# A chunked delta-rule scan: large products split into quadrant products, and two moves between engines

## The chip, the cores and the metric

The kernel runs on one core of one Trainium2 chip. The metric is the device time of one execution in microseconds (us), from the first to the last instruction of the program with what lies around it. Engines are named as in the profile: PE (TensorE, with its weight loads shown apart as PEld), DVE (VectorE), ACT (ScalarE), POOL (GpSimd) and SP (SyncE, which issues the DMA transfers). Each engine runs its own list of instructions in the order in which the program was written; engines wait for each other by semaphores alone.

## The reference

The model is two blocks in a row on a sequence of 2048 tokens of width 1024. The change touches one part of the first block: the gated delta rule, 4 heads of 128, once forward and once backward over the sequence. For each direction and head:

```
decay = exp(where(incl, g[i] - g[j], -inf))              # g: running sum of the gates in a chunk
m     = where(strict, (k*beta) @ k.T * decay, 0)         # key Gram matrix with decays
t_inv = inverse of (I + m)                               # unit lower triangular
per chunk, in order:
  v_new = t_inv @ (v*beta) - (t_inv @ (k*beta*exp(g))) @ state
  o     = (q*exp(g)) @ state + (q @ k.T * decay) @ v_new
  state = state * exp(g_last) + (k*exp(g_last - g)).T @ v_new
```

Around it stand the projections, a convolution, windowed attention with sinks, an output projection, and the whole second block. None of these is changed.

## The kernel before

The kernel is a row of stages, each a block of its own; the scan is `delta_scan` (L905 to L1555). It works on tiles of 128 tokens, 16 of them, one per step, and all 16 steps are written out one after the other. Both directions (d = 0 and 1) go through each step together, one from the front of the sequence and one from its end. In step i the kernel does two things side by side: it inverts I + m for the tile of step i + 1, and it runs the recurrence of step i. It also prepares the decays of step i + 2.

**The inversion** goes by levels: from the inverses of blocks of 1 (then 2, 4, 8, 16, 32) it makes those of blocks twice as large. A level n is a product `level_y` (L1399, y = neg_m times the odd columns of u), a copy on DVE under a mask (`fill`, L1156, into z), a product `level_u` (L1413, tt times z), a copy on ACT (`copy_u`, L1290, back into u) and on DVE a transpose of u (`turn`, L1148 for d = 0, L1151 in two halves for d = 1, into tt), which the next `level_u` reads. A level product is 16 matmuls of the program: 4 heads, 2 directions, 2 halves of 64 tokens, each 64x64 by 64x32. The level of 64 is done by smaller products: `last_y` (L1426, with a transpose by the identity on L1433), a copy on DVE (`last_level`, L1162, into yx), and `last_x` (L1445).

**The recurrence** has five large products per direction, each 4 matmuls of 128x128 by 128x128, one per head: `state_keys` (L1454, keys by state, into bank 2), `query_state` (L1478, into bank 1), `new_values` (L1463, the inverse by vd, bank 2), `key_values` (L1470, bank 2) and `query_new` (L1485, added to bank 1). Of each direction's four PSUM banks, bank 0 holds the levels and bank 3 the decays' row and the transposes of L1433. On DVE `state_term` (L1170, four operations, one per head) makes vd out of the first product, and `next_state` (L1178, four as well) makes the new state out of the fourth. ACT copies v_new and o out of PSUM (L1308, L1313).

**The decays** begin with `row` (L1384): PE transposes a column of running sums, broadcast to 128x128, so that each row holds all sums. ACT makes from it the decays `dec` (L1263, L1270) and `erow` (L1273). DVE multiplies the key Gram matrix kk with dec (`lower_decay`, L1125), and ACT multiplies that with minus beta (`lower_beta`, L1278) into neg_m. `first_level` (L1131) and `first_turn` (L1139, L1142) on DVE start the next inversion from it. POOL makes `intra` (L1093), `gate_q` (L1086), `gate_k` (L1081) and `gate_v` (L1076), two directions each, out of the packed tile `pk`. SP loads pk (L1027, two loads of 1.3 MB per step), kk, the gates, and stores o (L1046).

**Order.** In `step` of PE one large product of one direction stands between each two level products: ys(0), row, us(0), state_keys(0), ys(1), state_keys(1), us(1), query_state(0), and so on to query_new. A matmul on f32 tiles is shown by the trace as two matmuls, and each with a weight load of its own. The orders of DVE, ACT and POOL are written out by hand in their own `step` functions.

Of the kernel before, what the change touches and what calls it, by code (L numbers as in the profile page):

```python
# [35 lines left out]
P = 128  # L36
# [29 lines left out]
START = 1  # L66
# [838 lines left out]
def delta_scan(nc, consts, z_masks, t1_masks, pack, gates, o, warm):  # L905
# [9 lines left out]
    with Ctx(nc, "ds", USED) as c:  # L915
# [63 lines left out]
        stored = c.sems("stored", 2)  # L979
        block = c.open_block()  # L980
# [92 lines left out]
        def _(pool):  # L1073
# [21 lines left out]

            def step(j, b, more):
                i = 2 * j + b
                if more:
                    for d in D:
                        intra(i + 1, j + b, 1 - b, d)  # L1100
                    for d in D:
                        gate_q(i + 1, 1 - b, d)
                    for d in D:
                        gate_k(i + 1, j + b, 1 - b, d)
                    for d in D:
                        gate_v(i + 1, 1 - b, d)
# [15 lines left out]
        def _(dve):  # L1122
# [60 lines left out]
            def step(j, b, more):  # L1183
# [72 lines left out]
        def _(act):  # L1256
# [58 lines left out]
            def step(j, b, more):  # L1315
# [21 lines left out]
                if more > 1:  # L1337
                    lower_beta(i + 2, b, 0)
# [3 lines left out]
                if more > 1:  # L1342
                    lower_beta(i + 2, b, 1)
# [36 lines left out]
        def _(pe):  # L1380
            def row(i, d):
                pe.wait_ge(early_in[d], 32 * i + 32 + START)
                for h in range(4):
                    mm = nc.tensor.transpose(ps[d][:, 3, cols[h]], ga[d][:, G_CUM, h:h + 1].to_broadcast([P, P]),  # L1384
                                             ident[:])
                mm.then_inc(row_done[d], 1)
# [63 lines left out]
            def state_keys(i, u, b, d):  # L1450
                pe.wait_ge(pack_in[d][b], 16 * u + 16 + START)
                pe.wait_ge(state_done[d], i + START)
                for h in range(4):
                    mm = nc.tensor.matmul(ps[d][:, 2, cols[h]], pk[d][b][:, h // 2, part(d, "k_fm"), cols[h % 2]],  # L1454
                                          state[d][:, h, :], start=True, stop=True)
                mm.then_inc(ks_done[d], 1)

            def new_values(i, d):
                pe.wait_ge(uf_copied[d], i + 1 + START)
                pe.wait_ge(x_copied[d], i + 1 + START)  # L1460
                pe.wait_ge(vd_done[d], i + 1 + START)
                for h in range(4):
                    mm = nc.tensor.matmul(ps[d][:, 2, cols[h]], uf[d][:, h, :], vd[d][:, h, :], start=True, stop=True)  # L1463
                mm.then_inc(vnew_done[d], 1)

            def key_values(i, b, d):
                pe.wait_ge(gated[d], 2 * i + 2 + START)
                pe.wait_ge(vnew_copied[d], i + 1 + START)
                for h in range(4):
                    mm = nc.tensor.matmul(ps[d][:, 2, cols[h]], kdec[d][b][:, h, :], vnew[d][:, h, :], start=True,  # L1470
                                          stop=True)
                mm.then_inc(kv_done[d], 1)

            def query_state(i, b, d):
                pe.wait_ge(gated[d], 2 * i + 2 + START)
                pe.wait_ge(o_copied[d], i + START)
                for h in range(4):
# [2179 lines left out]
```

## Time and profile before

| | |
|---|---|
| three runs | 3189.27, 3190.91, 3197.0 us; median 3190.91 us |
| profiled execution | span 3193.7 us from its first to its last instruction, 56404 instructions |
| busy share of the span | PE 94%, PEld 76%, DVE 56%, ACT 41%, POOL 17% |
| 15 of the 16 steps of the scan | 336.81 us (787.11 to 1123.92) |
| mean granted PE clock over the span | 0.966 of full speed |

The profiled execution is a run of its own; its span is a little above the median of the three runs. The page gives shares over the whole span, and the stages before and after the scan, 787.11 us and 2069.78 us of the span, are most of it, so what limits the scan has to be read from the scan's own stretch. "PEclk" in a row is the clock that PE was granted, as a share of full speed. "issue" is time in which an engine stood still without waiting for anything that the profile shows.

### The profile page before, as it was taken

Reading aid. Unit: us, or ns where it says so; the run is one execution under the profiler, and the core shown is the slowest. Engines: PE = TensorE matmul, PEld = TensorE weight load, DVE = VectorE, ACT = ScalarE, POOL = GpSimd, SP = SyncE. Lnnn points to the kernel's source line nnn. Section 1 sums busy time; section 2 is a strip of 40 time slices with the busy share of each in tenths; the row PEclk is TensorE's granted clock in tenths of the full one; section 3 lists DMA queues with packets and bytes.
Section 4 is the critical chain, followed back from the end, with each engine's and each line's share of the span. In section 5 each row is a group of like instructions: output and inputs, shape, how many; then the busy total and the mean of one; then the engine's idle time right before and its main releaser. Section 6 shows DMA issues by size and latency. Waiting matters only on the chain. (4 is left out here: it accounts for less than half of the span.)

```text
span 3193.7 us, 56404 instructions
## 1 busy us (share of the span) xinstructions
PE 2994.3 (94%) x21251; PEld 2424.3 (76%) x21272; DVE 1786.1 (56%) x3260; ACT 1294.1 (41%) x2704; POOL 551.9 (17%) x475
## 2 busy tenths in 40 slices
PE   7998999897999989899689999999999999989898
PEld 6886998775888856578468888878888757768687
DVE  5755443074776746655565785565775455544333
ACT  5222433154565558611433323433323277720132
POOL 0000000062343400032022322342333100000000
PEclk9999999998999989999899999999999989999999
DMA  4222775243454433255633223443223262143543
GB/s 140 79 79 79 249 263 181 69 145 135 171 179 151 142 104 101 79 188 188 215 110 106 80 67 106 142 164 106 70 70 115 96 205 97 35 177 151 205 145 118
DMA packets 287604, 423.38 MB, mean 133 GB/s; under 512 B 41472, under 2 KB 178688, under 8 KB 281600
## 3 DMA queue, kind: packets, MB, share of 16 engines
q1 hardware_dynamic: 238880, 383.87, 35.5%
q10 hardware_dynamic: 48480, 36.18, 3.6%
q8 instruction: 161, 2.64, 0.3%
q14 instruction: 83, 0.68, 0.1%
HBM read 270.56 MB, written 149.42 MB: 132 GB/s over the span
## 5 line engine op out<-in xcount | busy, mean ns | idle before, releaser
L114 PE MATMUL pj_pp<-h_hi,pj_whi 128*128 128x512 f32 x1152 | 450.2, 391 | 3.7 <-POOL h_lo L3086 3.7
L115 PE MATMUL pj_pp<-h_lo,pj_whi 128*128 128x512 f32 x1152 | 449.2, 390 | 0.0
L116 PE MATMUL pj_pp<-h_hi,pj_wlo 128*128 128x512 f32 x1152 | 449.2, 390 | 0.0
L114 PEld LDWEIGHTS pj_pp<-h_hi,pj_whi 128*128 128x128 f32 x1152 | 217.0, 188 | 49.2 <-issue 4.5
L2913 ACT CAST pj_whi<-w_raw 128x512 fp32r<-128x512 f32 x192 | 119.1, 622 | 326.7 <-PE pj_pp L116 318.1
L116 PEld LDWEIGHTS pj_pp<-h_hi,pj_wlo 128*128 128x128 f32 x1152 | 216.9, 188 | 45.2
L115 PEld LDWEIGHTS pj_pp<-h_lo,pj_whi 128*128 128x128 f32 x1152 | 217.0, 188 | 44.7
L2977 DVE TENSOR_TENSOR pj_wlo<-w_raw,pj_whi 128x512 fp32r<-128x512 f32 x192 | 160.0, 834 | 11.9 <-ACT pj_whi L2913 8.9
L114 PE MATMUL np_pp<-h_hi,np_whi 128*128 128x512 f32 x384 | 150.4, 392 | 0.0
L115 PE MATMUL np_pp<-h_lo,np_whi 128*128 128x512 f32 x384 | 149.9, 390 | 0.0
L116 PE MATMUL np_pp<-h_hi,np_wlo 128*128 128x512 f32 x384 | 149.8, 390 | 0.0
L2131 DVE CUSTOM_DVE_ANT_0 ca_neg<-ca_s,ca_bias 128x640 f32<-128x640 f32 (+4 forms) x128 | 89.9, 739 | 105.4 <-PE ca_s L2013 104.6
L3106 POOL TENSOR_TENSOR w_raw<-w_raw,pj_t 128x512 f32<-128x512 f32 x48 | 62.7, 1307 | 438.9 <-DVE pj_wlo L2977 438.9
L2913 ACT CAST pj_whi<-pj_t 128x512 fp32r<-128x512 f32 x96 | 59.6, 621 | 173.1 <-PE pj_pp L116 151.6
L1669 POOL TENSOR_TENSOR gr_sw<-gr_tab,gr_wrow 128x64 f32<-128x64 f32 x32 | 15.8, 523 | 639.4 <-DMA gr_ident<-in_consts 639.4
L345 DVE SCALAR_TENSOR_TENSOR np_acc<-np_pre,np_taps,np_acc 128x2048 f32<-128x2048 f32 (+3 forms) x60 | 115.5, 1925 | 2.1
L114 PE MATMUL mo_pp<-ahead_whi,mo_mhi 128*128 128x512 f32 x256 | 103.1, 403 | 0.5 <-DVE mo_mlo L2416 0.5
L2200 ACT COPY ca_prt<-ca_t 128x640 f32<-128x640 f32 (+4 forms) x128 | 80.1, 626 | 55.8 <-PE ca_t L2024 55.4
L115 PE MATMUL mo_pp<-ahead_wlo,mo_mhi 128*128 128x512 f32 x256 | 101.7, 397 | 0.0
L116 PE MATMUL mo_pp<-ahead_whi,mo_mlo 128*128 128x512 f32 x256 | 101.5, 397 | 0.0
L114 PE MATMUL fo_pp<-fo_whi,fo_mhi 128*128 128x512 f32 x256 | 99.7, 389 | 0.2 <-DVE fo_wlo L3439 0.2
L115 PE MATMUL fo_pp<-fo_wlo,fo_mhi 128*128 128x512 f32 x256 | 99.6, 389 | 0.0
(406 smaller groups left out, 7244.1 us busy)
## 6 DMA issues: line engine op xcount, KB each, us to landing
w_raw<-in_w_second SPq DMA_DIRECT2D x192, 256.0 KB, 2.9
ds_pk<-scratch_pack SPq DMA_DIRECT2D x32, 1280.0 KB, 7.5
scratch_pack<-rp_out SPq DMA_DIRECT2D x32, 512.0 KB, 2.7
scratch_sig_fm<-pj_ob SPq DMA_DIRECT2D x64, 256.0 KB, 2.1
mb_sg<-scratch_sig_fm SPq DMA_DIRECT2D x16, 1024.0 KB, 7.0
rp_fm<-scratch_qkv_fm SPq DMA_DIRECT2D x96, 128.0 KB, 2.8
scratch_qkv_fm<-np_acc SPq DMA_DIRECT2D x11, 1024.0 KB, 4.8
np_acc<-in_x SPq DMA_DIRECT2D x16, 512.0 KB, 4.1
```

What stands on the lines that cost most here:

```text
L114: nc.tensor.matmul(out, ah, bh, start=(first and i == 0), stop=False)
L115: nc.tensor.matmul(out, ah, bl, start=False, stop=False)
L116: mm = nc.tensor.matmul(out, al, bh, start=False, stop=(last and i == n - 1))
L345: nc.vector.scalar_tensor_tensor(out=acc[s][:, at], in0=pre[s][:, at.start + t:at.stop + t], scalar=taps[:, n, t:t + 1], in1=acc[s][:, at] ...
L1669: ins = nc.gpsimd.tensor_tensor(sw[s][:, :, k, a:a + HH], tab[s][:, 1, :, a:a + HH], wrow[:, k, b:b + HH].unsqueeze(1).to_broadcast([P, 2, ...
L2131: nc.vector.tensor_tensor_reduce(neg[g][:, 0:n * P], s_ps[g][:, 0:n * P], bias_of(bias, h)[:, b0:b0 + n * P], -scale, sink[:, 1, h:h + 1] ...
L2200: nc.scalar.copy(prt[m % 2][g][:, 0:n * P], t_ps[:, 0:n * P]).then_inc(pt_copied[g], 1)
L2913: nc.scalar.copy(whi[i], raw_of[i]).then_inc(hi_ready[i], 1)
L2977: nc.vector.tensor_tensor(wlo[i], raw_of[i], whi[i].bitcast(F32), ALU.subtract).then_inc(lo_ready[i], 1)
L3106: nc.gpsimd.tensor_tensor(raw[1][0], raw[1][0], t2[:], ALU.subtract).then_inc(t4_ready, 1)
```

## The change

Every large product is cut into quadrants. Before, one matmul of 128x128 by 128x128 made one head of one direction. Now a helper, `crossed`, makes the same with four matmuls of 64 rows by 64 columns of weights: contraction half r by output half g. It is called twice for each product. In the first call ("turn" 0) direction 0 contracts its first half of the rows and direction 1 its second half, for all heads; in the second call (turn 1) the halves are exchanged, and the result is added in PSUM. So each call handles both directions, and the order in `step` now has a half product of both directions where a whole product of one direction stood. The second call waits for a semaphore that the first call's last matmul raises (row_half, ks_half, ...). `row` is made in the same way, by 64x64 matmuls against the identity instead of transposes, in two calls on either side of ys(0).

`lower_decay` goes from DVE to POOL, where each direction stands ahead of that direction's `gate_v`. It now also waits for yx_done of an earlier step. On DVE `state_term` of direction 0 stands ahead of the fills of level 1 and that of direction 1 right behind them, and `next_state` of direction 1 stands in the same step behind that of direction 0, instead of behind the next step's fills(0). On ACT both `lower_beta` stand together behind copies(3).

```diff
+            def lower_decay(i, b, d):
+                pool.wait_ge(yx_done[d], i - 1 + START)
+                pool.wait_ge(decay_done[d], i + 1 + START)
+                nc.gpsimd.tensor_tensor(neg_m[d][b][:], heads(kk[d][:]), dec[d][:], ALU.mult).then_inc(mk_done[d], 1)
...
+                if more > 1:
+                    lower_decay(i + 2, b, 0)
+                if more:
+                    gate_v(i + 1, 1 - b, 0)
+                if more > 1:
+                    lower_decay(i + 2, b, 1)
+                if more:
+                    gate_v(i + 1, 1 - b, 1)
...
                 fills(0)
-                if i > 0:
-                    next_state(i - 1, 1 - b, 1)
                 turns(1)
+                state_term(i, b, 0)
                 fills(1)
-                state_term(i, b, 0)
+                state_term(i, b, 1)
                 turns(2)
                 fills(2)
-                state_term(i, b, 1)
-                if more > 1:
-                    lower_decay(i + 2, b, 0)
                 turns(3)
                 fills(3)
-                if more > 1:
-                    lower_decay(i + 2, b, 1)
                 turns(4)
                 fills(4)
+                next_state(i, b, 0)
                 if more > 1:
                     first_level(i + 2, b, 0)
                     first_turn(i + 2, b, 0)
-                next_state(i, b, 0)
+                next_state(i, b, 1)
...
-            def row(i, d):
-                pe.wait_ge(early_in[d], 32 * i + 32 + START)
+            def row(i, turn):
+                if turn == 0:
+                    for d in D:
+                        pe.wait_ge(early_in[d], 32 * i + 32 + START)
+                else:
+                    pe.wait_ge(row_half, i + 1 + START)
                 for h in range(4):
-                    mm = nc.tensor.transpose(ps[d][:, 3, cols[h]], ga[d][:, G_CUM, h:h + 1].to_broadcast([P, P]),
-                                             ident[:])
-                mm.then_inc(row_done[d], 1)
+                    for d in D:
+                        r = at_half[d ^ turn]
+                        for g in B:
+                            mm = nc.tensor.matmul(ps[d][at_half[g], 3, h * P + r.start:h * P + r.stop],
+                                                  ga[d][r, G_CUM, h:h + 1].to_broadcast([HP, HP]), ident[r, r],
+                                                  start=True, stop=True)
+                        if turn and h == 3:
+                            mm.then_inc(row_done[d], 1)
+                if turn == 0:
+                    mm.then_inc(row_half, 1)
+
+            def crossed(turn, i, half, bank, left, right, first, last, done=None, at=range(4)):
+
+                if turn:
+                    pe.wait_ge(half, i + 1 + START)
+                for h in at:
+                    for d in D:
+                        r = at_half[d ^ turn]
+                        for g in B:
+                            mm = nc.tensor.matmul(ps[d][at_half[g], bank, cols[h]], left(d, h)[r, at_half[g]],
+                                                  right(d, h)[r], start=(first and turn == 0 and h == 0),
+                                                  stop=(last and turn == 1 and h == 3), skip_group_check=True)
+                        if done and turn and h == 3:
+                            mm.then_inc(done[d], 1)
+                if turn == 0:
+                    mm.then_inc(half, 1)
...
+            def new_values(i, turn):
+                if turn == 0:
+                    for d in D:
+                        pe.wait_ge(uf_copied[d], i + 1 + START)
+                        pe.wait_ge(x_copied[d], i + 1 + START)
+                        pe.wait_ge(vd_done[d], i + 1 + START)
+                crossed(turn, i, nv_half, 2, lambda d, h: uf[d][:, h, :], lambda d, h: vd[d][:, h, :], True, True, vnew_done)
...
-                ys(0)
                 if more > 1:
                     for d in D:
                         pe.wait_ge(t_copied[d], i + 1 + START)
-                        row(i + 2, d)
+                    row(i + 2, 0)
+                ys(0)
+                if more > 1:
+                    row(i + 2, 1)
+                state_keys(i, j, b, 0)
                 us(0)
-                state_keys(i, j, b, 0)
+                state_keys(i, j, b, 1)
                 ys(1)
-                state_keys(i, j, b, 1)
+                query_state(i, b, 0)
                 us(1)
-                query_state(i, b, 0)
+                query_state(i, b, 1, range(2))
                 ys(2)
-                query_state(i, b, 1)
+                new_values(i, 0)
                 us(2)
-                new_values(i, 0)
+                new_values(i, 1)
                 ys(3)
-                new_values(i, 1)
+                query_state(i, b, 1, range(2, 4))
                 us(3)
                 key_values(i, b, 0)
                 ys(4)
                 key_values(i, b, 1)
                 us(4)
-                query_new(i, b, 0, range(4))
+                query_new(i, b, 0)
                 if more:
                     last_y(i + 1, 1 - b)
-                query_new(i, b, 1, range(2))
+                query_new(i, b, 1)
                 if more:
                     last_x(i + 1)
-                query_new(i, b, 1, range(2, 4))
```

The PE instructions from the start of a step, before and after. The names are those of the program, x16 counts the program's matmuls. This is the kernel before, from ys(0) of a step on:

```order
L1399 MATMUL ds_ps<-ds_u,ds_neg_m 64x32 x16
L1384 MATMUL ds_ps<-ds_ident,ds_ga 128x128 x8
L1413 MATMUL ds_ps<-ds_z,ds_t 64x32 x16
L1454 MATMUL ds_ps<-ds_state,ds_pk 128x128 x4
L1399 MATMUL ds_ps<-ds_u,ds_neg_m 64x32 x16
L1454 MATMUL ds_ps<-ds_state,ds_pk 128x128 x4
L1413 MATMUL ds_ps<-ds_z,ds_tt 64x32 x16
L1478 MATMUL ds_ps<-ds_state,ds_qg 128x128 x4
```

And this is the changed kernel, whose L1398 is `row`, L1414 the matmul of `crossed`, L1433 `level_y` and L1447 `level_u`:

```order
L1398 MATMUL ds_ps<-ds_ident,ds_ga 64x64 x16
L1433 MATMUL ds_ps<-ds_u,ds_neg_m 64x32 x16
L1398 MATMUL ds_ps<-ds_ident,ds_ga 64x64 x16
L1414 MATMUL ds_ps<-ds_state,ds_pk 64x128 x16
L1447 MATMUL ds_ps<-ds_z,ds_t 64x32 x16
L1414 MATMUL ds_ps<-ds_state,ds_pk 64x128 x16
L1433 MATMUL ds_ps<-ds_u,ds_neg_m 64x32 x16
L1414 MATMUL ds_ps<-ds_state,ds_qg 64x128 x16
L1447 MATMUL ds_ps<-ds_z,ds_tt 64x32 x16
L1414 MATMUL ds_ps<-ds_state,ds_qg 64x128 x8
```

Where 4 matmuls of 128x128 stood between two levels there are now 16 of 64x128, `row` has 32 matmuls instead of 8, and the products come one place earlier: state_keys now stands ahead of us(0).

The DVE instructions from the end of one step into the next, in the kernel before: the start of the inversion for d = 0 (t is the tile t1), next_state(0), yx, the start for d = 1, and then the next step's fills(0), next_state(1), turns(1), fills(1) and state_term(0):

```order
L1131 COPY_PREDICATED ds_t<-ds_tmask,ds_neg_m 64x128 x2
L1139 STREAM_TRANSPOSE ds_u<-ds_t 128x256
L1178 SCALAR_TENSOR_TENSOR ds_state<-ds_state,ds_gb,ds_ps 128x128 x4
L1162 COPY ds_yx<-ds_ps 64x256 x2
L1131 COPY_PREDICATED ds_t<-ds_tmask,ds_neg_m 64x128 x2
L1142 STREAM_TRANSPOSE ds_u<-ds_t 64x256 x2
L1156 COPY_PREDICATED ds_z<-ds_zmask,ds_ps 128x128 x2
L1178 SCALAR_TENSOR_TENSOR ds_state<-ds_state,ds_gb,ds_ps 128x128 x4
L1148 STREAM_TRANSPOSE ds_tt<-ds_u 128x256
L1151 STREAM_TRANSPOSE ds_tt<-ds_u 64x256 x2
L1156 COPY_PREDICATED ds_z<-ds_zmask,ds_ps 128x128 x2
L1170 SCALAR_TENSOR_TENSOR ds_vd<-ds_ps,ds_gb,ds_vb 128x128 x4
```

The same place in the changed kernel, where L1191 is next_state, L1169 a fill and L1183 state_term:

```order
L1191 SCALAR_TENSOR_TENSOR ds_state<-ds_state,ds_gb,ds_ps 128x128 x4
L1144 COPY_PREDICATED ds_t<-ds_tmask,ds_neg_m 64x128 x2
L1152 STREAM_TRANSPOSE ds_u<-ds_t 128x256
L1191 SCALAR_TENSOR_TENSOR ds_state<-ds_state,ds_gb,ds_ps 128x128 x4
L1175 COPY ds_yx<-ds_ps 64x256 x2
L1144 COPY_PREDICATED ds_t<-ds_tmask,ds_neg_m 64x128 x2
L1155 STREAM_TRANSPOSE ds_u<-ds_t 64x256 x2
L1169 COPY_PREDICATED ds_z<-ds_zmask,ds_ps 128x128 x2
L1161 STREAM_TRANSPOSE ds_tt<-ds_u 128x256
L1164 STREAM_TRANSPOSE ds_tt<-ds_u 64x256 x2
L1183 SCALAR_TENSOR_TENSOR ds_vd<-ds_ps,ds_gb,ds_vb 128x128 x4
L1169 COPY_PREDICATED ds_z<-ds_zmask,ds_ps 128x128 x2
```

next_state(1) has moved from behind the fills(0) to ahead of the copies of yx, and state_term(0) from behind the fills(1) to ahead of them.

## Rows read from the trace of the kernel before

**Rows 1.** The page's first line.
```profile
span 3193.7 us, 56404 instructions
```

**Rows 2.** Stretches: from:to, length; PE, PEld, DVE, ACT, POOL busy; PEclk, DMA, GB/s.
```profile
787.11:1123.92 336.81, 316.60 (x6841) 281.55 (x6840) 248.38 (x730) 202.09 (x609) 134.51 (x114) 0.95 0.45 155
```

**Rows 3.** PE timeline: start, length, instructions, [idle before, releaser].
```profile
904.38 0.67 PE L1399 MATMUL ds_ps<-ds_u,ds_neg_m 64*64 64x32 f32 x32 [0.50 <-DVE ds_u L1142]
...
909.37 0.67 PE L1413 MATMUL ds_ps<-ds_z,ds_tt 64*64 64x32 f32 x32
909.97 1.16 PE L1478 MATMUL ds_ps<-ds_state,ds_qg 128*128 128x128 f32 x8
911.06 0.67 PE L1399 MATMUL ds_ps<-ds_u,ds_neg_m 64*64 64x32 f32 x32
...
912.75 0.67 PE L1413 MATMUL ds_ps<-ds_z,ds_tt 64*64 64x32 f32 x32
```

**Rows 4.** DVE timeline around the same levels.
```profile
903.23 0.90 DVE L1142 STREAM_TRANSPOSE ds_u<-ds_t 64x256 f32<-64x256 f32 x2
...
910.37 0.45 DVE L1148 STREAM_TRANSPOSE ds_tt<-ds_u 128x256 f32<-128x256 f32 x1 [0.44 <-ACT ds_u L1290]
910.85 0.89 DVE L1151 STREAM_TRANSPOSE ds_tt<-ds_u 64x256 f32<-64x256 f32 x2
911.77 0.50 DVE L1156 COPY_PREDICATED ds_z<-ds_zmask,ds_ps 128x128 f32<-128x128 int32 x2
912.17 1.12 DVE L1170 SCALAR_TENSOR_TENSOR ds_vd<-ds_ps,ds_gb,ds_vb 128x128 f32<-128x128 f32 x4
```

**Rows 5.** Waits of PE, 787.11:1123.92: us in all, times, longest.
```profile
PE ds_ps L1413 <- issue: 4.4, 3, 2.0
PE ds_ps L1399 <- issue: 4.2, 4, 1.9
PE ds_ps L1463 <- issue: 2.2, 2, 1.3
PE ds_ps L1470 <- issue: 1.2, 1, 1.2
```

**Rows 6.** DMA queues, 787.11:1123.92: packets, MB, share.
```profile
q8 instruction: 55, 0.90, 1.1%
```

**Rows 7.** PE timeline, three restarts.
```profile
824.56 0.85 PE L1399 MATMUL ds_ps<-ds_u,ds_neg_m 64*64 64x32 f32 x19 [1.80 <-issue]
...
980.84 0.60 PE L1463 MATMUL ds_ps<-ds_vd,ds_uf 128*128 128x128 f32 x4 [0.90 <-issue]
...
1075.20 0.31 PE L1413 MATMUL ds_ps<-ds_z,ds_tt 64*64 64x32 f32 x5 [1.55 <-issue]
```

**Rows 8.** DMA queues, 822.0:822.2.
```profile
q8 instruction: 1, 0.02, 30.0%
```

**Rows 9.** DMA queues, 1072.7:1072.85.
```profile
q8 instruction: 1, 0.02, 42.7%
```

**Rows 10.** DMA queues, 826.9:827.05.
```profile
q8 instruction: 1, 0.02, 38.8%
```

**Rows 11.** DMA queues, 1077.2:1077.3.
```profile
q8 instruction: 1, 0.02, 58.0%
```

**Rows 12.** DMA queues, 982.1:982.3.
```profile
q8 instruction: 1, 0.02, 40.8%
```

**Rows 13.** The stretch behind the restart at 824.56, columns as in rows 2.
```profile
824.57:838.22 13.65, 13.65 (x179) 12.44 (x179) 5.82 (x17) 3.21 (x10) 1.27 (x1) 0.50 0.18 51
```

**Rows 14.** DMA queues, 911.1:914.6.
```profile
q1 hardware_dynamic: 278, 1.35, 97.0%
```

**Rows 15.** PE timeline of the last step.
```profile
1126.11 1.95 PE L1454 MATMUL ds_ps<-ds_state,ds_pk 128*128 128x128 f32 x16
1127.90 1.95 PE L1478 MATMUL ds_ps<-ds_state,ds_qg 128*128 128x128 f32 x16
```

**Rows 16.** Groups by line, POOL: busy, mean ns of one, idle before.
```profile
L1093 POOL TENSOR_TENSOR ds_a_t<-ds_pk,ds_dec 128x512 f32<-128x512 f32 x28 | 35.6, 1271 | 147.7 <-PE ds_ps L1485 147.7
```

More of the change, by code:

```diff
@@ L979, in delta_scan @@
         stored = c.sems("stored", 2)
+        row_half, ks_half, qs_half, nv_half, kv_half, qn_half = [
+            c.sem(f"{n}_half") for n in ("row", "ks", "qs", "nv", "kv", "qn")]
         block = c.open_block()
@@ L1104, in step @@
                         gate_k(i + 1, j + b, 1 - b, d)
-                    for d in D:
-                        gate_v(i + 1, 1 - b, d)
+                if more > 1:
[6 more added lines that the diff above has]
+                    gate_v(i + 1, 1 - b, 1)
             for d in D:
@@ L1336, in step @@
                 copies(2)
-                if more > 1:
-                    lower_beta(i + 2, b, 0)
                 for d in D:
@@ L1342, in step @@
                 if more > 1:
-                    lower_beta(i + 2, b, 1)
+                    for d in D:
+                        lower_beta(i + 2, b, d)
                 copies(4)
@@ L1448, in last_x @@
                             mm.then_inc(x_done[d], 1)
[L1450 to L1477, printed above, removed]
-                    nc.tensor.matmul(ps[d][:, 1, cols[h]], qg[d][b][:, h, :], state[d][:, h, :], start=(h == 0),
-                                     stop=False, skip_group_check=True)
@@ L1481, in query_new, with state_keys @@
-            def query_new(i, b, d, at):
-                pe.wait_ge(a_ready[d], i + 1 + START)
-                pe.wait_ge(vnew_copied[d], i + 1 + START)
-                for h in at:
-                    mm = nc.tensor.matmul(ps[d][:, 1, cols[h]], a_t[d][b][:, h, :], vnew[d][:, h, :], start=False,
-                                          stop=(h == 3), skip_group_check=True)
-                    if h == 3:
-                        mm.then_inc(o_done[d], 1)
+            def state_keys(i, u, b, turn):
+                if turn == 0:
+                    for d in D:
+                        pe.wait_ge(pack_in[d][b], 16 * u + 16 + START)
+                        pe.wait_ge(state_done[d], i + START)
+                crossed(turn, i, ks_half, 2, lambda d, h: pk[d][b][:, h // 2, part(d, "k_fm"), cols[h % 2]],
+                        lambda d, h: state[d][:, h, :], True, True, ks_done)
@@ new lines, in query_state, with query_new @@
+            def query_state(i, b, turn, at=range(4)):
+                if turn == 0:
+                    for d in D:
+                        pe.wait_ge(gated[d], 2 * i + 2 + START)
+                        pe.wait_ge(o_copied[d], i + START)
+                crossed(turn, i, qs_half, 1, lambda d, h: qg[d][b][:, h, :], lambda d, h: state[d][:, h, :], True, False,
+                        at=at)
+            def query_new(i, b, turn):
+                if turn == 0:
+                    for d in D:
+                        pe.wait_ge(a_ready[d], i + 1 + START)
+                        pe.wait_ge(vnew_copied[d], i + 1 + START)
+                crossed(turn, i, qn_half, 1, lambda d, h: a_t[d][b][:, h, :], lambda d, h: vnew[d][:, h, :], False, True, o_done)
@@ L1533, in _ @@
             pe.wait_ge(ident_in, 16 + START)
-            for d in D:
-                row(0, d)
+            row(0, 0)
+            row(0, 1)
             keep_warm(nc, spare[0], warm, 22)
@@ L1544, in _ @@
                         pe.wait_ge(erow_done[d], 1 + START)
-                        row(1, d)
+                    row(1, 0)
+                    row(1, 1)
                 else:
```

8 lines of the change are left out of this document (added).

## Prediction

> **What bounds the kernel now.** I read the views in this order: the page for the span, one table of stretches for the scan, the timeline of PE and then of DVE inside one step, the waits of PE, and last the DMA queues in narrow stretches. The stages follow each other on one core, and the change touches the scan alone, so what the scan gains or loses goes into the span of 3193.7 us [rows 1]. That span is 2.8 us over the median of the runs, 3190.9; I work out a difference and add it to the median.
>
> From the first to the last step's copies of yx (L1162) the scan takes 336.81 us for 15 of its 16 steps, 22.45 us each, with PE busy 316.60 us of it, DVE 248.38 and POOL 134.51 [rows 2]. So PE looks like the bound. Two things speak against reading it so simply.
>
> First, the loop from one u product to the next. L1413 starts at 909.37 and again at 912.75 [rows 3]. Between them ACT copies u, DVE transposes it from 910.37 on, and the fills of z, which stand behind the transposes in DVE's queue, run from 911.77 to 912.27 [rows 4]. PE starts about 0.25 us after such a DVE end: the transpose L1142 ends at 903.23 + 0.90 = 904.13 [rows 4] and PE goes on at 904.38 [rows 3]. So the loop could close at 912.52, and PE, busy with the product between, is only 0.23 us later. A faster PE gains 0.23 us per level, no more.
>
> Second, PE's instructions themselves. PE waits 4.4 + 4.2 + 2.2 + 1.2 = 12.0 us, ten times, for "issue", that is for no semaphore [rows 5]. In the same 336.81 us queue 8 fetched 55 pieces of 16 KB [rows 6] while PE ran 6841 matmuls and 6840 weight loads [rows 2]: 249 of them per fetch. Eight of these waits are longer than 0.7 us; each ends 2.3 to 2.55 us after a fetch started, 2.44 in the mean, and the next fetch starts 1.4 to 2.5 us after PE goes on, 2.1 in the mean. The first and the last of the eight, and the one with the shortest gap behind: PE goes on at 824.56, 1075.20 and 980.84 [rows 7]. The fetches ahead of the first two start within 822.0:822.2 [rows 8] and 1072.7:1072.85 [rows 9], those behind the three within 826.9:827.05 [rows 10], 1077.2:1077.3 [rows 11] and 982.1:982.3 [rows 12]. The gap behind is a time and not a number of instructions: at 824.57 the granted clock has fallen to 0.50, PE runs 358 instructions in 13.65 us [rows 13], so some 62 in that gap of 2.4 us, while behind 1075.20, at 41 per us as in [rows 2], some 84 fit into 2.05 us. I read this as one piece of 249 recorded instructions being fetched while the one before runs, never two ahead: a piece cannot take less than 2.1 + 2.44 = 4.55 us. Today a piece lasts 336.81 / 55 = 6.1 us and hides that, except when the fetch stands behind the loads of ds_pk: over 911.1:914.6 queue 1 holds 97% of the DMA engines [rows 14], and queue 8 is not listed.
>
> The Trainium skill ("Runtime: NRT & Kernel Launch", section "Instruction fetch mechanics") says that an engine fetches the next 16 KiB page of 256 instructions while it runs the current one, and that crossing a page is mostly hidden; the rows agree with the first half, not with the second, by 12.0 us of waits [rows 5]. The same section gives PE room for eight pages; if PE fetched that far ahead, fetching would pace nothing, and the time would be that of rival A.
>
> **The change part by part.**
> - Instructions. The ten products of a step are 8 matmuls each on the chip (4 heads, each in two passes), 80 in all, each with its weight load: 160 instructions. Now each head has four quadrant matmuls per direction, so 320 matmuls and 320 loads: 640. The row product goes from 16 instructions to 128. The rest (ten level products of 64, three small ones of 32) stays at 736. A step has 912 before (13681 / 15, rows 2) and 1504 after: 1504 / 249 = 6.05 pieces instead of 3.67.
> - A half product on PE. Sixteen full products in a row, with no change of form between, take 1127.90 - 1126.11 = 1.79 us [rows 15], 0.112 each. A half product is 8 such rounds of 128 columns if its four quadrants run side by side: 0.9 us. The level rows show four quadrants side by side for 32 columns (32 matmuls in 909.97 - 909.37 = 0.60 us, 19 ns each, rows 3); for 128 columns nothing shows it, so the bounds are 0.9 and 32 x 0.112 = 3.6 us, and I take 0.9 with the level rows. Two halves for both directions then cost what two full products cost. What goes away is the change of form: a product between two levels takes 911.06 - 909.97 = 1.09 us [rows 3] against 0.90 in a row, 0.19 more, ten times a step and some three times around the small products: 2.5 us of PE per step.
> - lower_decay leaves DVE for POOL. A product of that size with dec takes POOL 1271 ns [rows 16], so 2.5 us more on POOL per step, and somewhat less off DVE. POOL is idle for 60% of the stretch [rows 2]. Behind the added wait for decay_done stands only gate_v, whose vb is needed a step later. I cost both at nothing; if POOL came late with the next a_t, a few tenths per step.
> - state_term(0) now stands in front of fills(1) on DVE: 1.12 us [rows 4] inside one of the level loops. next_state(1) moves from behind fills(0), where DVE would have waited for ACT, into DVE's chain between the last level of one step and the first of the next: another 1.1 us, four operations of the same kind and size as state_term. Against these stand 4 x 0.23 us of the level loops and some 0.4 us of shorter PE pieces in that chain. Net + 0.9 us per step.
> - The waits for the halves (row_half, ks_half and so on) let PE wait for its own first half. A level product of up to 0.60 us lies between, against a delay of about 0.25 us: between nothing and 0.1 us each, ten per step; I take nothing.
>
> **The sum.** By fetches a step takes 6.05 x 4.55 = 27.5 us. One fetch per step meets the loads of ds_pk; they hold it for between 0 and the 3.5 us of [rows 14], say 2. That is 29.5, and I take 30, because waits of the loops that fall into a piece which is already long add to it. It is over the 22.45 + 0.9 = 23.35 us that the loops alone would give, so fetching sets the pace. (30 - 22.45) x 15 = 113 us; the last step, 2.6 pieces against the 9 us that its products take now, adds 3, and the last but one, which has no row, saves 2. 3190.9 + 114 = 3305 us. With the shortest of both gaps, 1.4 + 2.3 = 3.7 us, a step is 22.4 + 2 = 24.4 and the kernel 3223 us; with the longest, 2.5 + 2.55, and the whole 3.5 us, 34.1 a step, + 175 + 1, 3367 us.
>
> **The rivals.**
> - A: fetching keeps up when more is asked of it. Then the loops decide: + 0.9 us x 15 = + 14, 3205 us. For it: today a piece is asked for every 6.1 us, so no row shows the limit in steady running. Against it: all eight waits end with a fetch, and a reserve of a second piece would have bridged them.
> - B, the other side: PE is the bound, as its 316.60 of 336.81 us [rows 2] have it, and the 2.5 us of form changes per step come off, 15 x 2.5 = 38: 3153 us. It decides if fetches cost no more than now and DVE's loop has over 0.5 us of slack per level. Against it: 912.52 against 912.75 above.
> - C: PE idles some 2 us in each piece, and after such a wait the granted clock has gone to 0.50, from 2.4 to 1.2 GHz, for 13.65 us [rows 13]. If it stays there through most of the scan, PE, busy 316.60 / 15 = 21 us a step now, needs twice 21 - 2.5, 37 us with no wait of its own left in it: + 14.5 x 15 = + 218, 3409 us. In part this lies inside the forecast, since a PE that fetching paces has time to give.
>
> **How the numbers follow.** Forecast 0.77, A 0.09, B 0.08, C 0.06. Below about 0.3% (9.6 us) a difference can't be told. B and a small part of A give 0.09 for faster; A at the low end of its 0.9 us gives 0.03 for no change, and the rest, 0.88, is slower. The range reaches from A's end, with the shortest gaps inside it, to a little over the longest gaps: 3212 to 3375 us. It leaves out B, C and part of A.
>
> **What would show it.** Right: about 91 fetches of queue 8 over the same 15 steps instead of 55; "issue" as PE's main wait, over 100 us in place of 12; the copies of yx 30 us apart; PE's busy share clearly under 94%; a fetch start some 2.4 us ahead of most restarts of PE; half products of about 0.9 us with 32 matmuls. Wrong: steps under 24 us with few "issue" waits (A, or B if under 22), half products of 1.5 us and more (the quadrants not side by side), or a clock of 0.50 through most of the stage (C).

## The result and the profile after

The changed kernel takes 3289.47 us in the median of four runs (3284.57 to 3296.51), against 3192.16 us of the kernel before in the same comparison: a ratio of 1.0307, 95% interval [1.0288, 1.0327]. It is 97 us slower. Its profiled execution spans 3294.7 us.

The page's first line of the changed kernel, and below it two stretches of its trace (columns as in rows 2): the 15 steps between the first and the last step's copies of yx, and 3.41 us behind one of the long waits.

```profile
span 3294.7 us, 65935 instructions
```
```profile
786.18:1222.07 435.89, 324.21 (x11201) 295.74 (x11198) 251.93 (x705) 198.95 (x608) 163.60 (x142) 0.86 0.35 121
832.46:835.87 3.41, 3.41 (x103) 3.41 (x99) 1.32 (x3) 0.86 (x3) 0.00 (x0) 0.50 0.03 9
```

Fifteen steps take 435.89 us where they took 336.81 [rows 2], 29.06 us each where it was 22.45: that is + 99.1 us, nearly all of the 101.0 us between the two profiled spans. PE runs 22399 instructions in them instead of 13681 and is busy for 324.21 us instead of 316.60, 74% of the time instead of 94%. The granted clock is 0.86 in the mean instead of 0.95, and 0.50, 1.2 GHz, behind this long wait, as the second line shows.

PE's waits in the 15 steps of the changed kernel (us in all, times, longest), and queue 8 there:

```profile
PE ds_ps L1414 <- issue: 75.5, 46, 4.0
PE ds_ps L1447 <- DVE ds_z L1169: 16.1, 27, 1.1
PE ds_ps L1433 <- DVE ds_u L1155: 9.0, 5, 2.4
PE ds_ps L1433 <- ACT ds_uf L1303: 4.2, 9, 0.5
PE ds_ps L1447 <- issue: 3.4, 7, 1.0
PE ds_ps L1433 <- issue: 0.7, 1, 0.7
```
```profile
q8 instruction: 89, 1.46, 1.4%
```

Waits for "issue" come to 79.6 us where they were 12.0 [rows 5], and 89 pieces are fetched where there were 55 [rows 6]; 22399 instructions in 89 pieces are 252 each. The forecast of over 100 us of such waits was too high. In the kernel before, PE's waits for other engines were these:

```profile
PE ds_ps L1399 <- DVE ds_u L1142: 6.6, 13, 0.7
...
PE ds_ps L1413 <- DVE ds_z L1156: 0.7, 1, 0.7
PE ds_ps L1399 <- ACT ds_uf L1295: 0.5, 2, 0.3
```

So + 67.6 of the 99.1 us are issue waits, + 15.4 us waits for the fills (z), + 2.4 us for the first turn (u), + 3.7 us for uf, and 7.6 us a PE that is busy longer: 96.7 us in all.

PE's timeline around one of the long waits of the changed kernel:

```profile
880.48 0.62 PE L1447 MATMUL ds_ps<-ds_z,ds_t 64*64 64x32 f32 x32
880.92 1.09 PE L1414 MATMUL ds_ps<-ds_state,ds_pk 64*64 64x128 f32 x32
881.82 0.62 PE L1433 MATMUL ds_ps<-ds_u,ds_neg_m 64*64 64x32 f32 x32
...
886.36 0.89 PE L1414 MATMUL ds_ps<-ds_vd,ds_uf 64*64 64x128 f32 x20
890.50 0.91 PE L1414 MATMUL ds_ps<-ds_vd,ds_uf 64*64 64x128 f32 x10 [3.26 <-issue]
```

A half product of 32 matmuls takes 881.82 - 880.92 = 0.90 us, and the level product ahead of it 0.44 us, where it took 0.60 between whole products [rows 3]. Level and product together take 1.34 us instead of 1.69 [rows 3]: here the quadrants themselves made PE quicker. Then PE stops for 3.26 us in the middle of a product, 20 matmuls into it, with no semaphore to wait for.

Two stretches of the changed kernel's DMA queues, 883.5:888.0 and 888.0:888.2 (packets, MB, share):

```profile
q1 hardware_dynamic: 333, 1.62, 92.9%
```
```profile
q1 hardware_dynamic: 15, 0.08, 91.9%
q8 instruction: 1, 0.02, 32.2%
```

While queue 1 brings the next pk (as in rows 14), queue 8 gets nothing for 4.5 us; its fetch starts at 888.08, and PE goes on 2.42 us later. Such a wait, of 3.2 to 4.0 us, comes once in 14 of the 15 steps, each time in new_values (the product that reads vd). In all 14 the fetch starts 4.8 to 5.1 us after the first packet of the two loads, which together take 8.4 to 9.1 us: it is held by about the first of them and gets through beside the second. Of all waits for issue, the 39 that are longer than 0.7 us make 73.8 of the 79.6 us, and each of them ends 2.2 to 2.9 us after a fetch has started.

### The profile page after: what moved, and what is told of

Its sections match the earlier page's. It is cut to its first block and busy times, and to the rows that moved or that the text cites. A ratio compares the mean times of both kernels' runs of the same rounds, so it can differ in the third digit from the quotient of the medians.

```text
span 3294.7 us, 65935 instructions
## 1 busy us (share of the span) xinstructions
PE 3002.6 (91%) x26008; PEld 2434.1 (74%) x26008; DVE 1798.7 (55%) x3236; ACT 1292.9 (39%) x2704; POOL 575.2 (17%) x503
## 5 line engine op out<-in xcount | busy, mean ns | idle before, releaser
L1161 DVE STREAM_TRANSPOSE ds_tt<-ds_u 128x256 f32<-128x256 f32 x64 | 28.5, 445 | 146.6 <-ACT ds_u L1298 146.6
L1414 PE MATMUL ds_ps<-ds_vd,ds_uf 64*64 64x128 f32 x1024 | 62.1, 362 | 49.1 <-issue 48.3
L1298 ACT COPY ds_u<-ds_ps 128x128 f32<-128x128 f32 x160 | 35.0, 272 | 178.1 <-PE ds_ps L1447 178.1
```

The source lines that it names most:

```text
L1161: ins = nc.vector.transpose(tt[d][:], u[d][b][:])
L1298: nc.scalar.copy(half(u[d][b][:], LEVELS[n + 1], 1 - d), packed(ps[d][:, 0, 4 * QP:8 * QP], LEVELS[n + 1])).then_inc(u_copied[d], 1)
L1414: mm = nc.tensor.matmul(ps[d][at_half[g], bank, cols[h]], left(d, h)[r, at_half[g]], right(d, h)[r], start=(first and turn == 0 and h == 0 ...
```

## The experiments

Twelve kernels were run. "Steps" below are the 15 steps of the profiled execution, cut as above. Two theories stood against each other first: F, that fetching PE's instructions sets the pace, and O, that the new order on DVE, ACT and POOL does.

**Whole matmuls in the new order.** Each half product is made of 4 whole matmuls, the row by transposes; order and waits are those of the change.

```diff
-                for h in at:
+                for h in ((2 * turn, 2 * turn + 1) if len(at) == 4 else (at.start // 2 + 2,)):
                     for d in D:
-                        r = at_half[d ^ turn]
-                        for g in B:
-                            mm = nc.tensor.matmul(ps[d][at_half[g], bank, cols[h]], left(d, h)[r, at_half[g]], ...
+                        mm = nc.tensor.matmul(ps[d][:, bank, cols[h]], left(d, h), right(d, h), ...
...
```

> The changed kernel with its order, its places and its waits, but each half product made of 4 whole matmuls (two heads of both directions) instead of 16 quadrants, and the row made by transposes: about 912 instructions of PE per step again instead of 1504. Theory F (fetching PE's instructions sets the pace): the loops decide again, 22.45 + 0.9 = 23.4 us per step, about 3205 us, between 3190 and 3225; issue waits back to some 12 us in all. Rival O (the new order on DVE, ACT and POOL and the waits between halves cost the time): the order is all still there, so 3265 us and more.

Measured: 3251.73 us, ratio 1.0181 [1.0157, 1.0204]; steps of 26.82 us. Neither theory had it. Without the quadrants 38 us come back, but the new order with its paired halves, at the old number of instructions, costs 61 us. PE's waits in its 15 steps:

```profile
PE ds_ps L1418 <- DVE ds_u L1155: 21.1, 12, 2.4
PE ds_ps L1464 <- ACT ds_tt L1294: 12.1, 14, 0.9
PE ds_ps L1418 <- issue: 7.2, 4, 2.4
PE ds_ps L1432 <- DVE ds_z L1169: 7.2, 10, 0.8
```

**Half the columns.** From the second step on every quadrant matmul of the products has 64 columns; the second half of each product is left out.

```diff
+                n = HP if i else P
-                            mm = nc.tensor.matmul(ps[d][at_half[g], bank, cols[h]], left(d, h)[r, at_half[g]],
-                                                  right(d, h)[r], ...
+                            mm = nc.tensor.matmul(ps[d][at_half[g], bank, h * P:h * P + n], left(d, h)[r, at_half[g]],
+                                                  right(d, h)[r, 0:n], ...
```

> The changed kernel with every quadrant matmul at 64 columns instead of 128 from the second step on (the second half of the columns of each product is left out): the same instructions, half of their work. Theory F: a step keeps its 6 fetches of about 4.6 us, so 3265 to 3290 us. Rival W (PE's own work sets the pace, for the quadrants are dear or the granted clock is down for a part of the stage): ten half products of 0.9 us become half as long, 4.5 us less per step, 68 us in all, about 3220 us.

Measured: 3278.40 us, ratio 1.0271 [1.0246, 1.0295]; steps of 27.74 us, 89 fetches, 79.9 us of issue waits. Half of the products' work gave back 11 us, not 68. The granted clock fell to 0.73 from 0.86, so PE's busy time went down by 27 us only, to 296.85; but PE is busy for 71% of these steps, and the waits for issue stayed as they were: PE's work is not what sets the pace.

**Small loads of pk.** From the third step on one row of 256 bytes is loaded, and the first tiles' data are used again.

```diff
-                        load_pack(i + 2, b, d)
+                        sp.dma_start(pk[d][b][0:1, 0, 0, 0:64], pack[tile_of(d, i + 2), 0, 0:1, 1 - d, 0:64]).then_inc(
+                            pack_in[d][b], 16)
```

> The changed kernel with the loads of pk from the third step on cut to one row of 256 bytes (the data of the first two tiles are used again). Theory F with a fetch held by these loads: the one issue wait per step of about 3.3 us falls to 1 us or less, so 2 to 2.5 us less per step, 30 us in all, about 3258 us. If the loads do not hold the fetch: 3289 us as before, with the 3.3 us wait still there.

Measured: 3234.92 us, ratio 1.0133 [1.0111, 1.0155]; steps of 24.95 us. The loads cost 55 us here, not 30: the longest issue wait falls from 4.0 to 1.6 us, the issue waits from 79.6 to 52.4 us, and the mean clock rises from 0.86 to 0.98. Its 15 steps (columns as in rows 2):

```profile
787.27:1161.48 374.21, 285.98 (x11201) 255.94 (x11199) 244.81 (x706) 198.49 (x608) 163.53 (x142) 0.98 0.15 43
```

So per step 1.8 us of issue waits went, and 2.5 us of a PE that was busy longer at the lower clock (324.21 against 285.98 us in all).

**The old order under the new PE code.** POOL, DVE and ACT as in the kernel before.

```diff
                 fills(0)
+                if i > 0:
+                    next_state(i - 1, 1 - b, 1)
                 turns(1)
+                fills(1)
                 state_term(i, b, 0)
-                fills(1)
-                state_term(i, b, 1)
                 turns(2)
...
```

> The changed kernel's PE code alone: the orders of POOL, DVE and ACT are those of the kernel before (lower_decay on DVE). Theory F: the instructions are all there, 1504 per step, so within 15 us of the changed kernel, 3275 to 3295 us. Rival O: back to 3190 to 3215 us.

Measured: 3285.67 us, ratio 1.0289 [1.0266, 1.0312]; steps of 28.25 us. It is where F had it, but partly by luck, and not by fetches alone: the pair of new_values now waits for a vd that the old order makes late.

```profile
PE ds_ps L1409 <- DVE ds_vd L1172: 31.8, 15, 2.1
PE ds_ps L1409 <- issue: 27.8, 39, 1.6
PE ds_ps L1409 <- DVE ds_state L1180: 17.2, 14, 1.7
```

**The old order and small loads together.** The edits of the last two.

> The changed kernel's PE code with the old orders of POOL, DVE and ACT, and the loads of pk from the third step on cut to one row (old data are used again): nothing of the new order and no clash of a fetch with these loads. Theory F: 89 fetches for 15 steps still, one per 4.2 to 4.55 us, so 25 to 27 us per step and 3230 to 3260 us. Rival L (with the loads away the loops set the pace, and the 24.95 us per step of the run with the new order and small loads was its loops): 23 us per step or less, 3200 us or less.

Measured: 3261.44 us, ratio 1.0238 [1.0204, 1.0272]; steps of 26.56 us. The expectation of F was missed by a little at its upper end, and the run says nothing on the pace: the same 49.0 us of waits for vd and state are in it, with 29.3 us of issue waits. This order does not fit this PE code.

**The moves by themselves.** In the kernel before, first next_state of direction 1 alone is moved, then lower_decay alone goes to POOL (with both lower_beta behind copies(3)).

```diff
                 fills(0)
-                if i > 0:
-                    next_state(i - 1, 1 - b, 1)
...
                 next_state(i, b, 0)
+                next_state(i, b, 1)
```

> The kernel before with one move of the change alone: next_state of direction 1 right behind that of direction 0, in DVE's chain between two inversions. Theory S (in the run with whole matmuls in the new order PE waited 1.85 us per step for the first turn behind it, and the granted clock fell to 0.50 behind that wait): PE's waits for the first turn rise from 6.6 us to over 20, the granted clock falls at many boundaries, 3210 to 3240 us. Rival (it costs no more than its own 1.1 us per step, or is hidden): 3191 to 3206 us, clock as before.

Measured: 3191.64 us, ratio 1.0001 [0.9981, 1.0021]; PE's waits for the first turn are 8.0 us against 6.6. Theory S falls: in the old order of PE the move is covered.

```diff
                 turns(2)
                 fills(2)
                 state_term(i, b, 1)
-                if more > 1:
-                    lower_decay(i + 2, b, 0)
...
```

> The kernel before with the other move alone: lower_decay on POOL, and both lower_beta of ACT behind copies(3); PE's and the rest of DVE's order as before. If DVE's level loops set the pace there, levels 3 and 4 are each up to 0.6 us shorter: 3172 to 3185 us. If these loops had room, or the late lower_beta holds copies(4) or the start of the next inversion: 3190 to 3215 us.

Measured: 3189.88 us, ratio 1.0003 [0.9988, 1.0019]. It gains nothing and costs nothing, and DVE's level loops had room for it.

**Small loads in the kernel before.** The edit of the third run.

> The kernel before with the loads of pk from the third step on cut to one row (old data are used again). Theory F: the few long issue waits of before are fetches held by these loads; without them, and without the slow clock behind them, the steps of 28.4, 28.5 and 24.9 us fall to about 21, so 20 us less, about 3170 us. If fetches are not held by the loads: 3190 us, with the issue waits still there.

Measured: 3164.55 us, ratio 0.9931 [0.9904, 0.9958]; steps of 20.44 us, granted clock 1.00, and of the issue waits of [rows 5] none is left. The clash of the fetches with these loads cost the kernel before 26 us. Its 15 steps (columns as in rows 2):

```profile
782.98:1089.57 306.59, 298.02 (x6841) 265.75 (x6839) 248.42 (x729) 201.64 (x609) 134.58 (x114) 1.00 0.17 51
```

**The new order with neither quadrants nor large loads.** The first edit with the third.

> The run with whole matmuls in the new order (912 instructions of PE per step), with the loads of pk from the third step on cut to one row (old data are used again): the new order without quadrants and without a clash. With quadrants the same order and small loads took 24.95 us per step. Theory F (there, too, the 89 fetches set the pace): with 55 fetches 22 to 23.5 us per step, 3185 to 3210 us. Rival L (the loops of the new order took the 24.95 us): 24.5 us and more per step, 3225 to 3240 us.

Measured: 3237.94 us, ratio 1.0147 [1.0118, 1.0175]; steps of 24.88 us. Rival L is right: without quadrants and without a clash the new order takes as long as with quadrants (24.95), 4.44 us per step more than the old one (20.44). PE hardly waits for issue here (0.9 us in all); it waits 26.7 us for the first turn of d = 1 and 12.1 us for t. This trace shows where these two waits come from. DVE, POOL, ACT and PE at the end of one step of this run:

```profile
961.64 0.74 DVE L1176 COPY ds_yx<-ds_ps 64x256 f32<-64x256 f32 x2
962.41 2.72 DVE L1145 COPY_PREDICATED ds_t<-ds_tmask,ds_neg_m 64x128 f32<-64x128 int32 x2
965.17 0.89 DVE L1156 STREAM_TRANSPOSE ds_u<-ds_t 64x256 f32<-64x256 f32 x2
```
```profile
962.30 2.53 POOL L1096 TENSOR_TENSOR ds_a_t<-ds_pk,ds_dec 128x512 f32<-128x512 f32 x2 [8.29 <-PE ds_ps L1401]
```
```profile
962.16 0.59 ACT L1322 COPY ds_ob<-ds_ps 128x512 f32<-128x512 f32 x1 [2.60 <-PE ds_ps L1401]
962.64 0.42 ACT L1295 COPY ds_tt<-ds_ps 64x128 f32<-64x128 f32 x2
```
```profile
963.21 0.68 PE L1465 MATMUL ds_ps<-ds_yx,ds_tt 64*64 64x64 f32 x16 [0.86 <-ACT ds_tt L1295]
963.82 0.65 PE L1392 MATMUL ds_ps<-ds_ident,ds_ga 128*128 128x128 f32 x4
966.32 1.08 PE L1419 MATMUL ds_ps<-ds_u,ds_neg_m 64*64 64x32 f32 x32 [1.85 <-DVE ds_u L1156]
967.33 1.11 PE L1392 MATMUL ds_ps<-ds_ident,ds_ga 128*128 128x128 f32 x4
```

The two copies under a mask that begin the next inversion for d = 1 take 2.72 us, while POOL makes both a_t. And on ACT copy_o(0) waits 2.60 us for query_new, and copy_t, for which PE waits, stands behind it. In the kernel before, POOL's two a_t stood 3.0 us apart, and the copies of d = 1 fell between them:

```profile
901.05 1.27 POOL L1093 TENSOR_TENSOR ds_a_t<-ds_pk,ds_dec 128x512 f32<-128x512 f32 x1 [8.80 <-PE ds_ps L1485]
904.06 1.27 POOL L1093 TENSOR_TENSOR ds_a_t<-ds_pk,ds_dec 128x512 f32<-128x512 f32 x1 [1.73 <-PE ds_ps L1485]
```
```profile
902.30 0.90 DVE L1131 COPY_PREDICATED ds_t<-ds_tmask,ds_neg_m 64x128 f32<-64x128 int32 x2
```

Behind PE's wait of 1.85 us the level product takes 1.08 us instead of 0.67, for the granted clock is 0.50 there, as the stretch behind it shows (columns as in rows 2):

```profile
966.32:971.10 4.78, 4.78 (x77) 4.43 (x77) 0.50 (x2) 0.48 (x2) 3.01 (x3) 0.50 0.10 39
```

The masked copies of the first level over the 15 steps, by lines (x60, busy, mean ns, idle before): in the kernel before, in the changed kernel, and in this run.

```profile
L1131 DVE COPY_PREDICATED ds_t<-ds_tmask,ds_neg_m 64x128 f32<-64x128 int32 x60 | 26.3, 439 | 0.9
```
```profile
L1144 DVE COPY_PREDICATED ds_t<-ds_tmask,ds_neg_m 64x128 f32<-64x128 int32 x60 | 43.7, 728 | 0.9
```
```profile
L1145 DVE COPY_PREDICATED ds_t<-ds_tmask,ds_neg_m 64x128 f32<-64x128 int32 x60 | 52.0, 866 | 0.9
```

Taken one by one, 32 of the 60 of this run have nothing on POOL beside them and take 0.44 us in the median, and 28 have POOL beside them for over 0.3 of their time and take 1.36 us. In the kernel before none of the 60 is of that second kind. DVE's transposes, fills and state operations take the same time beside POOL and alone (transposes 0.44 us both ways). The Trainium skill ("SBUF — State Buffer", section "Who interferes with whom") says that a DVE instruction with two inputs in SBUF contends with a GpSimd instruction that reads SBUF, and that the one that comes second waits for the whole of the other; the masked copy reads mask and neg_m from SBUF, and the rows agree: each of the 28 ends 0.30 us after the end of the POOL instruction that it met. It goes the other way too: in the kernel before with small loads lower_decay on DVE, which reads kk and dec, starts 0.17 us ahead of a gate_v on POOL, and that gate_v takes 1.42 us instead of 1.04, in all 14 such places. DVE and POOL in one of them:

```profile
938.61 0.68 DVE L1126 TENSOR_TENSOR ds_neg_m<-ds_kk,ds_dec 128x512 f32<-128x512 f32 x1
```
```profile
935.42 1.04 POOL L1077 TENSOR_TENSOR ds_vb<-ds_pk,ds_gb 128x512 f32<-128x512 f32 x1 [0.23 <-DVE ds_vd L1171]
938.78 1.42 POOL L1077 TENSOR_TENSOR ds_vb<-ds_pk,ds_gb 128x512 f32<-128x512 f32 x1 [2.32 <-DVE ds_vd L1171]
```

**POOL and DVE apart, t ahead of o, in the changed kernel.** Quadrants, order and loads of pk are kept; POOL waits for the first turn of d = 1, and ACT copies t before o.

```diff
                 if more:
+                    pool.wait_ge(u1_done[1], i + 2 + START)
                     for d in D:
                         intra(i + 1, j + b, 1 - b, d)
...
-                copy_o(i, 0)
                 if more:
                     for d in D:
                         copy_t(i + 1, d)
+                copy_o(i, 0)
```

> The changed kernel, quadrants, order and loads of pk as they are, with the two waits of its step's boundary taken away: POOL makes the next a_t only when DVE's first turn of direction 1 is done (so that the two do not run at once), and ACT copies t ahead of o of direction 0. In the trace no first-level copy over 0.5 us should be left (28 of 60 took 1.36 us or so beside POOL in the last run with whole matmuls), and no wait for the first turn over 1 us. Theory F (with quadrants the fetches set the pace and cover these waits): 28 us per step and more, 3270 to 3290 us. Rival O (the boundary's waits and the slow clock behind them are most of the loss, with quadrants too): the 61 us that the new order cost with whole matmuls come off, 3225 to 3245 us.

Measured: 3287.74 us, ratio 1.0310 [1.0283, 1.0337]; steps of 28.06 us. The 60 masked copies are back at 0.44 us, PE no longer waits for the first turn or for t, and the kernel is no faster in the median. Its waits are now mostly issue:

```profile
L1145 DVE COPY_PREDICATED ds_t<-ds_tmask,ds_neg_m 64x128 f32<-64x128 int32 x60 | 26.4, 440 | 0.9
```
```profile
PE ds_ps L1416 <- issue: 83.3, 55, 3.5
PE ds_ps L1449 <- DVE ds_z L1170: 10.0, 19, 1.0
PE ds_ps L1449 <- issue: 9.9, 12, 1.2
PE ds_ps L1435 <- ACT ds_uf L1304: 6.5, 14, 0.9
```

This is F's case, and the decisive one as long as the loads of pk are as they are: with the two waits taken away that the order brought, and that led the list in the run of whole matmuls, 93.9 us of issue waits stand where the kernel before has 12.0. The 15 steps of its profiled run take 420.97 us; that is 15 us less than in the changed kernel, and 84.2 us more than in the kernel before, of which 81.9 are issue waits. What no run shows is how fast whole matmuls in this order are without these two waits.

**Loads in pieces, in the kernel before.** A step's two loads of pk become four of 640 KB, one per level of the inversion; then eight, two per level.

```diff
-                        load_pack(i + 2, b, d)
+                        for n, (c, r0, r1) in enumerate(PIECES):
+                            if d or n:
+                                sp.wait_ge(u_copied[0], (i + 1) * NL + 1 + 2 * d + n + START)
+                            piece(i + 2, b, d, c, r0, r1)
...
```

> The kernel before with each step's two loads of pk cut into four of 640 KB, one issued per level of the inversion. Theory F: a fetch is held by at most one piece, some 1.8 us instead of 3.5, which 6.1 us per fetch mostly hides: most of the 26 us that small loads gave, 3165 to 3180 us. Rival (what holds a fetch is not the length of the load that is queued ahead of it, or the later pieces come late for POOL): 3187 us and more.

Measured: 3169.31 us, ratio 0.9938 [0.9915, 0.9962]; steps of 21.01 us, 5.3 us of issue waits, granted clock 1.00. It is 0.6% faster than the kernel before.

> The same with eight pieces of 256 or 384 KB, two per level. Theory F: a fetch is held by under 1.1 us, so no issue wait over 0.7 us and no slow clock behind one: 3162 to 3175 us, not slower than with four pieces. Rival: 3187 us and more.

Measured: 3171.12 us, ratio 0.9933 [0.9910, 0.9957]: the same. Pieces of 640 KB are short enough.

## Why the prediction was right, and what it mis-sized

The forecast was 3305 us, and the measured 3289.47 us lie in its range. The likeliest case was the right one, but that the number came so close is luck in part: its terms were not all the right size.

- **Instructions and pieces.** 1504 recorded instructions a step were forecast, and 22399 / 15 = 1493 were recorded; about 91 fetches were forecast, and 89 were made.
- **Fetches set the pace**, with the loads of pk beside them. The issue waits end behind fetches, and three runs bear it out: half the work in as many instructions gives back 11 us; the old number of instructions in the same order gives back 38; and with the boundary's other waits gone the loss is there as issue waits, 81.9 of 84.2 us in the steps. Without these loads it is not shown: there quadrants and whole matmuls in the new order take the same time (3234.92 and 3237.94 us), the one with 52.4 us of issue waits, the other with its waits for the first turn and t.
- **The step of 30 us** was measured as 29.06 and came from errors that cancelled. The piece could not take less than 4.55 us, the forecast said: with small loads 89 pieces took 374.21 us, 4.20 each, and two fetches started as little as 3.37 us apart. What was too long is the gap from PE's going on to the next fetch: 2.1 us in the mean of eight waits then, 1.5 us in the mean of the 40 waits over 0.7 us of the run with small loads. From a fetch to PE's going on it is 2.5 us there, near the 2.44 of the forecast. The hold by the loads, put at 2 us per step, measured (79.6 - 52.4) / 15 = 1.8 us. The sum had no term for the clock: the slow stretches behind the waits make PE busy 2.5 us longer per step (324.21 against 285.98 us with small loads, at a clock of 0.86 against 0.98), and the forecast had the clock only as rival C. A slip besides: the shortest gaps, with the forecast's own two small terms, give 3221 us and not 3223.
- **The loops' + 0.9 us per step** is the term that failed: 65.5 us over 15 steps with whole matmuls, 4.4 each. Both moves that the term was worked out from cost nothing by themselves in the old order of PE (the place of state_term was not tried alone). What the traces show in its place: with paired halves the products of both directions end together, at the second half of query_new. So POOL's two a_t start together and meet the first-level copies of d = 1, and copy_o(0), which stands ahead of copy_t on ACT, now waits for that half too. In the run with whole matmuls that is + 14.5 us of waits for the first turn and 12.1 us for t, and 342.62 us of busy PE instead of 316.60 at a clock of 0.89. This is read from the waits; no run took the two waits out of the kernel with whole matmuls. The note that lower_decay would cost POOL nothing holds by its own run; but it looked at POOL's idle share, and not at what POOL's instructions meet on DVE.
- **A half product of 0.9 us** is as forecast. The change of form, read from one pair, was worth 1.69 - 1.34 = 0.35 us per level and product, more than the 2.5 us per step of the forecast. Over whole steps less is left: with small loads PE is busy 285.98 us with quadrants and 298.02 in the kernel before, 0.8 us less per step. Some of it goes to the row product, whose 128 instructions the forecast counted but did not price: PE is busy with it for 21.3 us in the former run and 15.2 in the latter. In the changed kernel none of it reaches the time, since PE waits for instructions.
- **The rivals.** A and B are excluded by the time and by the issue waits. The + 0.9 us of A's 3205 us was wrong as well: the new order with neither quadrants nor a clash took 3237.94. C's slow clock is there in stretches, 0.86 in the mean and not 0.50.

The costs do not add: the order with whole matmuls + 61 us, quadrants with the boundary's two waits taken away + 99, both + 97. That fits a step that goes by the longer of the two. What stays open is the pace of fetches with nothing beside them: with small loads the new order with whole matmuls (24.88 us a step) and with quadrants (24.95) tie, so 4.20 us per piece is a bound and not a measured pace. Small loads in the kernel with the two waits taken away would have told it.

## What to carry to other kernels

Count the instructions of an unrolled loop before cutting matmuls into quadrants: here 0.35 us per product and level were won on PE, and 67.6 of the 99.1 us that the steps lost were further waits for issue, nearly all behind fetches. Look for waits that the profile calls "issue" and for what the DMA queues carry ahead of them: cutting two loads of 1.3 MB into pieces that are spread over the step gave 0.6% without touching PE's order. Where a change makes two results end together, ask what was staggered by them before, on POOL and DVE above all.

## What the runs showed of the hardware

Queue 8 got no fetch of PE's instructions through for 4.5 us while queue 1 was busy with a load, though a fetch is 16 KB on a queue of its own, and in 14 steps such a fetch started 4.8 to 5.1 us after the first packet of two loads of 1.3 MB; four loads of 640 KB spread over the step leave 5.3 us of issue waits where two of 1.3 MB made 12.0, and small loads leave none. A masked copy on DVE with both inputs in SBUF took 1.36 us beside POOL and 0.44 alone, and ended 0.30 us after the POOL instruction that it met, while transposes beside POOL were untouched. And a wait of PE can cost more than itself: without the loads the 15 steps of the kernel before are 30 us shorter (306.59 against 336.81), 12.0 us of it issue waits and 18.6 us a PE that is busy shorter (298.02 against 316.60) at a clock of 1.00 instead of 0.95; behind such a wait the clock was 0.50 for 13.65 us [rows 13].
